# Another order of the engines' work in the first half of a two-block network

### Which function is being tuned?

```python
zl = modulate(rmsnorm(x, norm1_w[l]), mod_l[0], mod_l[1]) @ w_in[l] + b_in[l]
ml_c, st_f, st_b = mlstm_branch(zc[..., OFF_ML:OFF_MLG], zc[..., OFF_MLG:OFF_GATE], ctx_grid, lp, st0, st0)
ml_l, _, _ = mlstm_branch(zl[..., OFF_ML:OFF_MLG], zl[..., OFF_MLG:OFF_GATE], lat_grid, lp, st_f, st_b)
x = x + mod_l[2] * token_mixer_out(zl, lat_grid, lp, ml_l)
x = x + mod_l[5] * hier_moe(modulate(rmsnorm(x, norm2_w[l]), mod_l[3], mod_l[4]), lp)
```

### What was edited?

TensorE: key product 2 comes ahead of the wait for the gate rows, key product 3 ahead of the wait for their copy, query product 0 ahead of the wait for the second copy; the flip product of the gates is cut in two; Hyena product 4 comes ahead of the wait for the scaled heads, and the modulation product 6 ahead of the filter taps. ScalarE: the conversions follow that order; the silus of the keys run before the last output-gate conversion, each behind its own convolutions; the tap squares come before Hyena conversion 5; modulation row 10 comes before the splits; each mixed tile is converted to its high part one tile later, and VectorE takes its low part one tile later too.

```diff
             in_keys(1)
+            in_keys(2)
             pe.wait_ge(S("rows_done"), 1)
...
             last.then_inc(S("gate_cols"), 1)
-            in_keys(2)
+            in_keys(3)
             pe.wait_ge(S("gate_copies"), 1)
-            mm(pm[0][:, 0:32], flip, ct[:, :, 4:8], True, True).then_inc(S("gate_back"), 1)
-            in_keys(3)
+            mm(pm[0][:, 0:16], flip, ct[:, 0:4, 4:8], True, True)
+            mm(pm[0][:, 16:32], flip, ct[:, 4:8, 4:8], True, True).then_inc(S("gate_back"), 1)
+            in_pair("q", 0)
             pe.wait_ge(S("gate_copies"), 2)
...
-            in_pair("q", 0)
             in_pair("q", 1)
...
             fn_tokens(3)
+            in_pair("h", 4)
             pe.wait_ge(S("hml_scaled"), 1)
...
-            in_pair("h", 4)
+            ada_on(6)
             taps(0)
-            ada_on(6)
             in_pair("h", 5)
...
             take_keys(2)
+            take_keys(3)
             act.wait_ge(S("gate_back"), 1)
...
-            take_keys(3)
+            take_pair("q", 0)
             act.wait_ge(S("back_rows"), 1)
...
-            take_pair("q", 0)
             take_pair("q", 1)
             mod_out(4)
             take_pair("o", 0)
+
+            act.wait_ge(S("conv_out"), 2)
+            nc.scalar.activation(kf, kf, ACT.Silu)
+            nc.scalar.activation(kc, kc, ACT.Silu)
+            act.wait_ge(S("conv_out"), 4)
+            nc.scalar.activation(qf, qf, ACT.Silu).then_inc(S("qk_silu"), 1)
             take_pair("o", 1)
-
-            act.wait_ge(S("conv_out"), 4)
-            nc.scalar.activation(qf, qf, ACT.Silu)
-            nc.scalar.activation(kf, kf, ACT.Silu)
-            nc.scalar.activation(kc, kc, ACT.Silu).then_inc(S("qk_silu"), 1)
...
             mod_out(6)
+            tap_squares(0)
             take_pair("h", 5)
-            tap_squares(0)
             energy_out(0)
...
             for i in range(WHOLE_GATES, 12):
                 take_pair("g", i)
+                if i == 4:
+                    mod_out(10)
                 split_to(split0 + 2 * (i - WHOLE_GATES) + 5)
-                if i in (4, 5):
-                    mod_out(i + 6)
+                if i == 5:
+                    mod_out(11)
...
+            def mixed_high(m):
+
+                act.wait_ge(S("mixed"), 2 * m + 2)
+                nc.scalar.copy(mix_h[:, m, :], mix[:, m, :]).then_inc(S("part_high"), 1)
+
             for m in range(KT):
                 split_to(br0 + 3 + 3 * m // 2)
-                act.wait_ge(S("mixed"), 2 * m + 2)
-                nc.scalar.copy(mix_h[:, m, :], mix[:, m, :]).then_inc(S("part_high"), 1)
+                if m:
+                    mixed_high(m - 1)
+            mixed_high(KT - 1)
             split_to(split1 + 3)
...
-                if m:
-                    mix_low(m - 1)
+                if m >= 2:
+                    mix_low(m - 2)
+            mix_low(KT - 2)
             mix_low(KT - 1)
```

### What does the profiler show before the change?

The page is one execution under the profiler, slowest core; times in us unless marked ns, Lnnn a source line. Parts: engine busy times, 40 slices in busy tenths (PEclk is TensorE's granted clock), DMA queues, the critical chain, the costliest instruction groups (busy, mean ns, idle before and its releaser), DMA issues.

```text
span 2171.3 us, 31801 instructions
## 1 busy us (share of the span) xinstructions
PE 2023.1 (93%) x13216; PEld 1728.0 (80%) x13216; DVE 1351.9 (62%) x1961; ACT 989.2 (46%) x1572; POOL 147.3 (7%) x140
## 2 busy tenths in 40 slices
PE   6999999987999988999999998999898999988998
PEld 2468666876888677999899986999896999867997
DVE  3355834656888776555777785555676544766455
ACT  2223343334888354444454553544463443454342
POOL 1000000020000230000001112000011000220000
PEclk9999999997999989999999999999999999999999
DMA  8142443543899433554443432455443455424452
GB/s 349 56 151 92 158 167 150 192 144 117 314 346 346 167 105 127 190 198 175 175 175 131 142 132 99 177 195 192 158 144 126 181 191 192 168 95 156 175 184 88
DMA packets 50208, 370.34 MB, mean 171 GB/s; under 512 B 5722, under 2 KB 5893, under 8 KB 10064
## 3 DMA queue, kind: packets, MB, share of 16 engines
q1 hardware_dynamic: 44928, 349.20, 43.5%
q0 software_dynamic: 4848, 18.64, 2.5%
q10 hardware_dynamic: 288, 0.47, 0.1%
HBM read 367.23 MB, written 1.05 MB: 170 GB/s over the span
## 4 chain that ended last, share of the span: by engine, by line
PE 81%; DVE 11%; ACT 4%; issue 2%; DMA 1%; POOL 1%; SPq 0%; ACTq 0%; DVEq 0%
PE pg L494 53%; PE pd L494 22%; PE pm L494 3%; DVE low L1922 2%; ACT high L1372 1%; DMA ring<-in_wstream 1%; DVE small L2267 1%; DVE rs L2303 1%; DVE rs L2302 1%; PE pm L1243 1%; DVE ar L2026 1%; ACT ar L1808 1%; DVE rs L2263 1%; DVE xs L2312 0%; PE pm L584 0%
## 5 line engine op out<-in xcount | busy, mean ns | idle before, releaser
L1922 DVE TENSOR_TENSOR low<-ring,high 128x1024 fp32r<-128x1024 f32 x572 | 687.0, 1238 | 306.2 <-ACT high L1372 305.3
L494 PE MATMUL pg<-xs,high 128*128 128x256 f32 x3904 | 700.4, 282 | 0.3
L1372 ACT CAST high<-ring 128x1024 fp32r<-128x1024 f32 x572 | 576.2, 1048 | 258.0 <-PE pg L494 132.4
L494 PEld LDWEIGHTS pg<-xs,high 128*128 128x128 f32 x3904 | 601.0, 188 | 9.6 <-issue 5.3
L494 PE MATMUL pg<-xs,low 128*128 128x256 f32 x1952 | 549.1, 281 | 0.0
L494 PEld LDWEIGHTS pg<-xs,low 128*128 128x128 f32 x1952 | 367.4, 188 | 0.0
L494 PE MATMUL pd<-high,hid 128*128 128x512 f32 x864 | 281.6, 395 | 4.5 <-DVE hid L2434 4.5
L494 PEld LDWEIGHTS pd<-high,hid 128*128 128x128 f32 x864 | 162.7, 188 | 42.2 <-DVE hid L2434 5.8
L494 PE MATMUL pg<-high,xs 128*128 128x256 f32 (+1 forms) x704 | 162.7, 323 | 22.1 <-DVE xs L2312 13.2
L494 PE MATMUL pd<-low,hid 128*128 128x512 f32 x432 | 170.4, 395 | 0.0
L494 PEld LDWEIGHTS pg<-high,xs 128*128 128x128 f32 x704 | 124.8, 206 | 33.1 <-issue 20.4
(11 more groups left out here) (388 smaller groups left out, 2516.3 us busy)
## 6 DMA issues: line engine op xcount, KB each, us to landing
ring<-in_wstream SPq DMA_DIRECT2D x226, 1024.0 KB, 4.8
ring<-in_experts SPq DMA_DIRECT2D x60, 1024.0 KB, 4.8
ring<-in_wstream SPq DMA_DIRECT2D x22, 2048.0 KB, 8.2
gb<-in_long_rows POOLq DMA_DIRECT2D x21, 512.0 KB, 4.7
hdec<-in_hy_decay POOLq DMA_DIRECT2D x4, 512.0 KB, 6.8
rh<-in_xt SPq DMA_DIRECT2D x1, 1024.0 KB, 11.5
rh<-in_ctx SPq DMA_DIRECT2D x1, 1024.0 KB, 20.0
cx<-in_cx_tables POOLq DMA_DIRECT2D x1, 1024.0 KB, 4.9
```

What stands on the lines that cost most here:

```text
L494: ins = nc.tensor.matmul(dst, lhs, rhs, start=start, stop=stop, skip_group_check=skip)
L1372: nc.scalar.copy(high[:, slot_of(s), :], ring[:, s % NRAW, :]).then_inc(S("high_done"), 1)
L1922: V.tensor_tensor(low[:, s % NRAW, :], ring[:, s % NRAW, :], high[:, slot_of(s), :].bitcast(F32), ALU.subtract).then_inc(S("low_done"), 1)
```

### How long did it take before?

| what | value |
|---|---|
| time, median of 3 runs | 2167.87 us (2163.2 to 2168.4) |
| span of the profiled execution | 2171.3 us |
| TensorE busy | 2023.1 us (93%) |
| VectorE busy | 1351.9 us (62%) |
| ScalarE busy | 989.2 us (46%) |
| GpSimd busy | 147.3 us (7%) |
| share of the chain that ended last | PE 81%, DVE 11%, ACT 4% |

### Did it help?

Run time went down by 1.3%.

The kernel after takes 2137.53 us (median of 4 runs, 2132.85 to 2139.3) against 2166.2 us for the kernel before (4 runs, 2163.2 to 2168.4): ratio 0.9867, 95% interval 0.9852 to 0.9881, so 26 to 32 us less, 28.7 us between the medians.

A forecast was written before the change was run, and what follows sets the result against it. TensorE was taken to set the end in the first half almost everywhere, so filled idle time is the gain: 11.2 + 6 + 1.8 + 9 = 28 us, giving 2140 us, 8 in 10 between 2130 and 2151 us.

The forecast's parts named there:

- Key stage, forecast 11.2 us: Gate, key and query products up to the scores: TensorE idle time filled, 6.0 us plus 5.19 us, together 11.2 us.
- one step of its reasoning: Key stage: key 3 and the convolutions come sooner, so the silus run under the last gate product; 5.19 us goes.
- 6.0 us: Key stage: key product 2 ahead of the gate wait removes 3.29 us of idling and takes 7.11 us, not 9.83.
- the 5.2 us forecast: Key stage: the 5.19 us wait in front of the scores goes, as the silus run under the last gate product.
- Hyena products and modulation row, forecast 6 + 1.8 us: Hyena stage: 6 us from h4, tap squares and modulation product; 1.8 us from the modulation row ahead of the splits.
- the 6 us: Hyena stage: heads' wait 2.3 us, squares no longer behind the h5 conversion 2.7 us, about 1 us from the modulation product.
- the heads' wait: Hyena stage: product h4 stands ahead of the wait on the normalised heads, counted as 2.3 us saved.
- The modulation row's 1.8 us: Hyena stage: the modulation row ahead of the splits saves its 1.8 us.
- Branch mixing, forecast 9 us: Mixing loop: conversion a tile later, loop spans two tiles, TensorE the slower; of 10.8 us of waits, 9 us saved.
- the 1.8 us of the forecast: Branch mixing: one wait of about 1.8 us kept, as the last conversion still precedes the splits of the output weights.
- Behind it, forecast as before: The experts behind the first half should start earlier and run as before; no gain counted there.
- The other side, forecast at 2175 us: Key 2's evacuation blocks the queries' bank, mixing gains a VectorE wait: few us lost, about 2175 us; slower 0.02.

### Why was the prediction right, and where its terms were not?

The main cause of the 28.7 us: TensorE, which the first half hangs on, stood idle in five places while ready work lay behind a wait in some list: its own products behind its own wait, or ScalarE's copies and silus behind a wait for something that they did not need. The new order puts that work ahead of the wait. The parts, each put alone into the kernel before: both parts of the key stage 11.5 us (8.4 to 14.5), the mixed tiles 9.7 us (5.8 to 13.6), the Hyena part 4.3 us (0.9 to 7.8), 25.5 us in all, against 28.7 us (26 to 32) for the whole. They add up within what the runs resolve. A sixth place, the wait for the heads, was filled too and brought nothing.

- **Key stage, forecast 11.2 us: right, 11.5 us.** The split inside it was off, and one step of its reasoning. Taking key product 2 ahead of the wait for the gates was to bring 6.0 us, from a wait of 3.29 us and from a key product that took 9.83 us in place of 7.11. With that product order alone the kernel took 2163.44 us, 3.2 us less (0.4 to 5.8). The 9.83 us belonged to the one execution that was read: three other traces with the old order have 8.76 to 8.83 us there, which would have made the term 5.0 us. The wait of 5.19 us for the silus ahead of the scores was to go because the key products, and with them the convolutions, came sooner. That step failed: with the product order alone the wait was still 5.19 us. The new place of the silus, ahead of the conversion that waits for the last output-gate product, removed it without any product moved, and brought 7.8 us (2.6 to 13.0) for the 5.2 us forecast. Products behind the wait ran faster too: first scores to first head sums took 13.5 to 16.3 us in four traces with the wait as it was, and 11.7 us in three without it.
- **Hyena products and modulation row, forecast 6 + 1.8 us: the 6 us was mis-sized.** The part alone brought 4.3 us (0.9 to 7.8). The 6 us were a wait of 2.3 us for the heads, one of 2.7 us for the tap squares, and about 1 us from a modulation product moved ahead of the filter taps. The step that failed is the first, the heads' wait counted as time that the new order saves. The taps start 9.65 to 9.68 us after VectorE has scaled the heads, in all eight traces and in either order, since VectorE works off a convolution and the product of the heads and their output gates before it lets the taps go. The wait for the heads went, and the one ahead of the taps grew from 1.59 to 2.28 us. The forecast saw that VectorE might hold the taps, and did not take the 2.3 us out of the sum for it. Behind that wait the clock took most of the rest or all of it. The wait for the tap squares and the modulation product (1.8 us) are gone from the stretch between the taps and the product that reads their squares; but over the taps and the Hyena product behind them the granted clock is 0.68 in the kernel after and 0.76 with this part alone, against 1.00 in four of the six traces of the old order, and they take 5.0 and 3.3 us longer than there. So the stretch is 15.7 us in the kernel after and 14.0 with this part alone, against 15.4 in those four traces; the 18.6 us of the trace that the forecast was read from are a slow case, met in one other trace. The modulation row's 1.8 us is borne out: from the first split gate to the first branch product it takes 74.4 us with the row ahead of the splits, and 76.2 to 78.1 without.
- **Branch mixing, forecast 9 us: right, 9.7 us (5.8 to 13.6)**, with only ScalarE's conversion moved. Eight tiles take 34.6 us for 43.7 us: TensorE is the slower side of the loop, as forecast. The sum behind the forecast is another: only 6.5 of the 10.8 us of waits stood in the tiles, and the tiles' matmuls also ran at a higher granted clock (0.96 before, 1.00 after). The rest of the waits stood in the output product behind the tiles. One stays there; it is 2.9 us and not the 1.8 us of the forecast, and the products behind it ran faster (19.8 us in the kernel after and 21.3 with the conversion alone, for 22.4 us), which the forecast did not count. That VectorE's low part moves a tile later adds nothing to the tiles.
- **Behind it, forecast as before: right.** From the first product of the experts' inputs to the end the traces take 1646.7 us before and after.
- **The other side, forecast at 2175 us** (a bank not free for the query product, a new wait on VectorE in the mixing loop) did not come: query product 0 starts at 111.33 us in the kernel after, right behind the gates, and the mixing loop has no wait.

Is the gain time waited or clock? TensorE's busy time fell by 16.5 us between the two traces, nearly half of the 36.6 us of the spans. Yet with useless matmuls in three of the waits, so that the order stayed and the granted clock in the score and output stretches rose from 0.88 and 0.87 to 1.00, the kernel gained 2 us at most likely (ratio 0.9991, interval 0.9975 to 1.0007). So the new order is shown as the cause, part by part; a share for the clock is seen in traces, and its size in the time stays open, in the mixing loop and the Hyena stage above all, where no wait was filled. The Trainium skill, "TensorE: Matmul & The Clock Gate", section "Part 1: The HAM clock gate", says that activity releases the throttle and that the slow stretch varies from run to run. The traces agree with both. The small gate products of the kernel before ran at a granted clock of 0.50, the 1.2 GHz level, behind 3.29 us of idling, and those of the kernel after at 1.00, the 2.4 GHz level, behind busy stretches. Yet in three other traces with the old order they ran at 0.96 to 1.00 behind the same 3.29 us, and only the key product after them was slow (0.81); and the stretch from scores to sums, in the old order, took 13.5, 13.5, 16.3 and 16.2 us in four executions.

### What carries over to other kernels?

On an engine that works off its list in order, look for rows whose bracket names a wait and whose next row does not need what was waited for; put the independent work first, and ask of each loop whether a chain over several engines closes once per iteration or once per two. Before a filled wait is counted as gained, look for what releases the next step: where that is another engine's list, as VectorE's was for the filter taps here, the wait only comes back one step later. Size such a change by the same stretch in several executions, since one trace can be some us longer than its kernel usually is.

### What did the runs show of the hardware that was not expected?

GpSimd's second add of a mixed tile became slower when VectorE worked beside it. Durations of that line in the kernel before and in the kernel after (min/median/max in ns):

```profile
L467 POOL TENSOR_TENSOR rh<-rh,ar x8: 722/732/736, 432.7 to 473.8; 128x256 f32<-128x256 f32 x8
```

```profile
L467 POOL TENSOR_TENSOR rh<-rh,ar x8: 730/1600/1607, 410.8 to 440.2; 128x256 f32<-128x256 f32 x8
```

In one tile of the kernel after, the rows of the first add (L465), of VectorE's low part and of the second add (L467) overlap:

```profile
426.53 0.85 POOL L465 TENSOR_TENSOR rh<-rh,ar 128x256 f32<-128x256 f32 x1 [2.16 <-DVE ar L2259]
```

```profile
426.70 1.75 DVE L1933 TENSOR_TENSOR low<-ring,high 128x1024 fp32r<-128x1024 f32 x1
```

```profile
427.45 1.60 POOL L467 TENSOR_TENSOR rh<-rh,ar 128x256 f32<-128x256 f32 x1
```

The low part takes 1.75 us there, against 1.22 to 1.23 us alone, and the second add 1.60 us against 0.73. The low part began during the first add, and the second add ends 0.60 us after the low part does, so the rows look like one waiting for the other in turn; that is a reading of their times and no more. In the first tile of the same kernel no low part runs beside the second add, and it takes 0.73 us; with ScalarE's conversion alone moved, six of the eight take 1.59 to 1.61 us. Before, the low parts waited for ScalarE while GpSimd added, so the two never met. It costs nothing here, because TensorE's 4.3 us a tile cover it. The Trainium skill, "GPSIMD Engine Reference", section "Specifications", says that GpSimd shares its SBUF interfaces with VectorE and meets contention with VectorE instructions of two SBUF inputs; the subtraction that makes the low part has two, and the rows agree.
